# Conditioning tiles issued from ScalarE's queue instead of SyncE's, and half of the look-ahead for the last stage's weights loaded later

## The chip, the cores and the metric

The kernel runs on the 8 NeuronCores of one Trainium2 chip. Every core computes 128 of the 1024 latent tokens (with 8 more on either side), and computes again what it needs of the others; the cores exchange nothing. The metric is device time in microseconds of the slowest core.

## What is computed

Two layers of a diffusion backbone over x (1, 1024, 1024), with a context of 256 tokens and a conditioning vector c. The parts that matter here:

```python
sh1, sc1, g1, sh2, sc2, g2 = split(silu_c @ ada_w[i] + ada_b[i], 6)   # both layers: 12 vectors of 1024
h_lat = rmsnorm(x_lat, norm1_w[i]) * (1 + sc1) + sh1
# layer 0: bidirectional retention over 1024 + 256 tokens, 4 heads; layer 1: centred pooling
x_lat = x_lat + g1 * mixer(h_lat)
x_lat = x_lat + g2 * swiglu(rmsnorm(x_lat, norm2_w[i]) * (1 + sc2) + sh2, ffn_w_in[i], ffn_w_out[i])
```

`ada_w` is 2 x 1024 x 6144 in float32, 50 MB. It is the "conditioning" of the title: every one of its bytes is read by every core, and used in one product with a single vector.

## The kernel before, in words

Everything is float32. A large matmul is made of three products of float32r parts: ScalarE (ACT) rounds an operand into a high part, VectorE (DVE) subtracts it to get the low part, and TensorE (PE) adds high x high, high x low and low x high. Small ones run on float32 directly.

The program is a sequence of phases. Each is a Block with one instruction stream for each engine, and all engines meet at its end. Inside a block the order on each engine is the order written in the code, and only semaphores join the engines. A DMA is issued by the stream in which it stands: a wait ahead of it holds back all that stands behind it in that stream.

- **Conditioning** (`phase_conditioning`): the first 2048 columns of `ada_w` by matmul, RMS statistics of the first half of the tokens, decay weights.
- **Keys** (`phase_keys`): 8 query panels (L915), then 16 units (`UNITS`, two halves of the tokens with 8 key panels each). A unit on PE is 48 products (L929), which the profile shows as 96 or fewer records; after each odd unit from 3 on come the scores of one head (`scores`, L894), and then come 8 "early gates" (L959, a panel each). In unit u ACT copies out the keys of unit u-1 (`copy_keys`, L699), starts two DMAs that swap halves of the keys (L705), and splits the weights of the next unit (`split_w`, L688); DVE rotates the keys of unit u-2 (`rotate`, `add_swapped`), splits (L776), weighs scores (L802), and adds conditioning tiles. The statistics of the second half of the tokens are taken meanwhile: squares (`square_back`, `add_square`), their mean on PE after unit `BACK_MEAN` (L938), the root on ACT and its spread over PE one unit later (L900), and from then on the scaling of that half (`UNIT_SCALED` k-tiles per unit).
- **Mix** (`phase_mix`): 8 more gates (L1094), then for each of 8 k-tiles the mixing of tokens by the retention weights (L1083).
- **Values** (`phase_values`): 16 value panels (L1224), group norms, the output projection (L1247).
- **Layer-0 FFN** (`phase_ffn`): 44 hidden panels (L1343) and 24 output panels (L1355); **pooling** (`phase_pool`); **the last FFN** (`phase_own_ffn`): 66 panels of 512 KB, which come from a ring of `OWN_RING` = 20.

Two streams of data pass through all this. **Weight panels** (`Panels`, 512 KB) go through a ring of `RING` = 5; panel i is issued (L114) once PE is done with panel i-5 (L111). **Conditioning tiles** (`AdaSums`) are the rest of `ada_w`, 42 MB in 80 tiles of 512 KB, 40 in keys and 40 in mix and values: tile m is issued (L205) once DVE has added tile m-4 (keys, `ADA_RING`) or m-6 (mix and values, `LATE_RING`) (L201). DVE multiplies a tile by a scalar of c and adds it up (L217 and L220); after 8 tiles PE turns the sums into columns (L227). `UNIT_TILES` and `MIX_TILES` say how many tiles DVE adds in each unit or k-tile; `tiles_by[u]` is their sum before unit u.

Before the change both streams are issued by SyncE (SP), one behind the other: in keys one panel, then the tiles up to four ahead of what DVE adds in that unit, and so on for 16 units (L663 to L668); in mix the panels up to the first five of the values, then x, then tiles (L1000 to L1002); in values four panels, the last two tiles, then the rest of the panels (L1125 to L1127). In the layer-0 FFN, SP puts two panels of the last stage (1 MB in one DMA) behind each 6 or so of the FFN's, ten times, until its ring of 20 is full (L1282 to L1285).

Of the kernel before, what the change touches and what calls it, by code (L numbers as in the profile page):

```python
# [21 lines left out]
KD = D // P  # L22
# [28 lines left out]
RING = 5  # L51
# [16 lines left out]
OWN_PANELS = PIECES * PIECE_PANELS + IT  # L68
OWN_RING = 20
TOGETHER = 2  # L70
SPLIT = 5
# [15 lines left out]
LATE = PAIRS - EARLY  # L87
UNIT_TILES = (0, 0, 2, 2, 2, 2, 3, 0) + (3, 3, 4, 3, 4, 3, 3, 1)
MIX_TILES = (0, 8, 4, 4, 4, 4, 4, 4)
BACK_SQUARED = (4, KD)  # L90
BACK_MEAN = 1
UNIT_SCALED = (0, 0, 0, 3, 3, 2)
W_RING = 4
# [80 lines left out]
class AdaSums:  # L174
# [22 lines left out]

    def load_to(self, sp, end):
        for m in range(self.loaded, end):
            if m >= self.slots:  # L200
                sp.wait_ge(self.step, self.steps(m - self.slots + 1))  # L201
            n, k = divmod(m, KD)
            at = self.first + 2 * n
            src = self.a["ada_rest"][at:at + 2, k // (KD // 2), :, k % (KD // 2), :].rearrange("c p n -> p c n")
            sp.dma_start(self.ring[:, m % self.slots], src).then_inc(self.arrived[m % self.slots], 16)  # L205
        self.loaded = max(self.loaded, end)
# [391 lines left out]
def phase_keys(nc, a, sem, scope_sb, c):  # L598
# [5 lines left out]
    with ExitStack() as st:  # L604
# [50 lines left out]
        with nc.Block() as block:  # L655
            @block.sync
            def _(sp):
                for dst, name in ((cos_q[:, :, :], "cos_q"), (sin_q[:, :, :], "sin_q"), (cos_row[:, :], "cos_row"),
                                  (sin_row[:, :], "sin_row"), (cos_col[:, :], "cos_col"), (sin_col[:, :], "sin_col")):
                    sp.dma_start(dst, a[name]).then_inc(tables_in, 16)  # L660
                panels.load_to(sp, K0 + 2)

                for u in range(UNITS):  # L663
                    panels.load_to(sp, K0 + u + 3)
                    c.ada.load_to(sp, min(tiles_by[u + 1] + ADA_RING, EARLY * KD))
                panels.load_to(sp, G0 + RING)
                c.ada.load_to(sp, EARLY * KD)
                panels.load_to(sp, G0 + EARLY_GATES + RING)  # L668

            @block.scalar  # L670
            def _(act):
# [63 lines left out]
                for u in range(UNITS):  # L735
                    if u:
                        copy_keys(u - 1)
                        if u < UNITS - 1:
                            split_w(2 * u + 2)
                            split_w(2 * u + 3)  # L740
                    if u <= BACK_MEAN:
                        for k in range(BACK_SQUARED[u - 1] if u else 0, BACK_SQUARED[u]):
                            square_back(k)
# [9 lines left out]
                    if u == UNITS // 2 - 1:  # L753
                        for k in range(KD):
                            split_h(1, k)
                copy_keys(UNITS - 1)
                for t in range(EARLY_GATES):
                    act.wait_ge(panels.done, G0 + t + 1)
                    nc.scalar.activation(c.silu_g[:, t, :], ps[:, t % G_BANKS, 0:WIN], ACT.Silu).then_inc(gated, 1)

            @block.vector
            def _(dve):
# [79 lines left out]
                for u in range(UNITS):  # L842
# [6 lines left out]
                    if 0 < u < UNITS - 1:  # L849
                        split_w(2 * u + 3)  # L850
                    if u <= BACK_MEAN:
                        for k in range(BACK_SQUARED[u - 1] if u else 1, BACK_SQUARED[u]):
                            add_square(k)
# [114 lines left out]
def phase_mix(nc, a, sem, scope_sb, c):  # L968
# [4 lines left out]
    with ExitStack() as st:  # L973
# [23 lines left out]
        with nc.Block() as block:  # L997
            @block.sync
            def _(sp):
                c.panels.load_to(sp, END_KEYS + RING)  # L1000
                sp.dma_start(c.x[:, :, :], a["x"]).then_inc(c.small_in, 16)
                c.late.load_to(sp, (LATE - 1) * KD + LATE_RING)  # L1002
                sp.wait_ge(c.small_in, 6 * 16)

            @block.scalar
            def _(act):
# [3 lines left out]
                def split_turned(k):  # L1010
# [4 lines left out]
                    nc.scalar.activation(ht_hi[:, k % 2, :], turned(k), ACT.Copy).then_inc(ht_high, 1)  # L1015

                for hd in range(2):
                    split_probs(hd)
# [4 lines left out]
                for t in range(EARLY_GATES, VT):  # L1023
                    act.wait_ge(c.panels.done, G0 + t + 1)
                    nc.scalar.activation(c.silu_g[:, t, :], c.ps[:, MIX_BANK + t % 2, 0:WIN], ACT.Silu).then_inc(gated, 1)
                for k in range(KD):
                    for pair in range(2):
                        act.wait_ge(mix_mm, 2 * k + pair + 1)
                        nc.scalar.activation(c.mixed[:, k, 2 * pair:2 * pair + 2, :].rearrange("p h n -> p (h n)"),
                                             summed(pair), ACT.Copy).then_inc(mixed, 1)  # L1030
                    if k + 2 < KD:
                        split_turned(k + 2)
# [70 lines left out]
def phase_values(nc, a, sem, scope_sb, c, next_norm):  # L1103

    ps, panels = c.ps, c.panels
    with ExitStack() as st:
# [15 lines left out]
        with nc.Block() as block:  # L1122
            @block.sync
            def _(sp):
                panels.load_to(sp, V0 + RING + 4)  # L1125
                c.late.load_to(sp, LATE * KD)
                panels.load_to(sp, END_MIX + RING)  # L1127

            @block.scalar
            def _(act):  # L1130
# [14 lines left out]
                for t in range(VT):  # L1145
# [4 lines left out]
                    if t > E and t % E == 2:  # L1150
                        square(t // E - 1)
                root(HEADS - 2)
                square(HEADS - 1)
# [108 lines left out]
def phase_ffn(nc, a, sem, scope_sb, c, norm, next_norm):  # L1262

    ps, panels, x, n, first = c.ps, c.panels, c.x, WIN, FFN0
    with ExitStack() as st:
# [9 lines left out]
        with nc.Block() as block:  # L1275
            @block.sync
            def _(sp):
# [3 lines left out]

                loads = OWN_RING // TOGETHER  # L1282
                for load in range(1, loads + 1):
                    panels.load_to(sp, FFN0 + RING + load * (FFN_PANELS - RING) // loads)
                    c.own_panels.load_to(sp, load * TOGETHER)  # L1285

            @block.scalar
# [433 lines left out]
```

## Time and profile before

| | us |
|---|---|
| median of 2 runs (746.53 and 747.99) | 747.26 |
| the profiled execution, device time | 748.76 |
| its span, slowest core (core 2) | 747.0 |
| spans of the 8 cores | 735.1 to 747.0 |
| mean granted clock of TensorE, core 2 | 0.939 |
| busy in the span: PE / DVE / ACT | 87% / 51% / 31% |

All rows below are of core 2, and their times are microseconds from the start of its span. "PE" rows are matmuls, "DVE", "ACT" and "SPq" rows the other engines' instructions and SyncE's DMA issues. In a row of the timeline the first number is the start, the second the length, xN the merged instructions, and the bracket at the end the idle time before it and what ended it. A clock of 1.00 is 2.4 GHz, one of 0.50 is 1.2 GHz.

### The profile page before, as it was taken

How to read it: one execution, taken by the hardware profiler on the slowest of the kernel's cores; microseconds unless marked ns; L12 is line 12 of the kernel's file. 1: busy time of each engine (PE TensorE's matmuls, PEld its weight loads, DVE VectorE, ACT ScalarE, POOL GpSimd, SP SyncE). 2: the span in 40 equal slices, each digit the busy share in tenths (PEclk: the TensorE clock that was granted, in tenths of full speed). 3: DMA queues.
4: the chain of work that ended last, by engine and by line, in shares of the span. 5: the costliest groups of instructions: out<-in, count | busy, mean ns of one | idle time of the engine just before them, and what ended most of it. 6: DMA issues, size and time to landing. Idle time of an engine off the chain costs nothing. (4 is left out here: it accounts for less than half of the span.)

```text
span 747.0 us, 10481 instructions; the slowest of 8 cores (735.1 to 747.0 us)
## 1 busy us (share of the span) xinstructions
PE 648.5 (87%) x4316; PEld 604.5 (81%) x4316; DVE 383.0 (51%) x515; ACT 229.3 (31%) x397; POOL 49.0 (7%) x37
## 2 busy tenths in 40 slices
PE   3599979999898599699993989899999994799995
PEld 1248979999897599699993979799899894688884
DVE  6935677887776350776403360200000007699995
ACT  3245734441121041112110200200012000788873
POOL 5800000000000000000000000110014002100000
PEclk9789989999999889889997989999999996899998
DMA  8996935869998658997644746799899980399960
GB/s 259 333 283 190 277 66 139 217 184 212 263 285 240 181 181 260 301 305 212 210 114 119 247 155 193 252 282 326 317 320 335 335 320 2 97 325 329 342 231 28
DMA packets 55327, 173.03 MB, mean 232 GB/s; under 512 B 5744, under 2 KB 6384, under 8 KB 49904
## 3 DMA queue, kind: packets, MB, share of 16 engines
q1 hardware_dynamic: 52560, 167.58, 72.2%
q10 hardware_dynamic: 2720, 4.79, 2.4%
q8 instruction: 34, 0.56, 0.3%
q14 instruction: 13, 0.11, 0.1%
HBM read 167.03 MB, written 0.52 MB: 224 GB/s over the span
## 5 line engine op out<-in xcount | busy, mean ns | idle before, releaser
L1343 PE MATMUL ps<-ffn_h,raw 128*128 128x144 f32 x704 | 89.9, 291 | 8.1 <-DMA raw<-in_w_hidden 5.3
L1343 PEld LDWEIGHTS ps<-ffn_h,raw 128*128 128x128 f32 x704 | 88.5, 193 | 9.5 <-DMA raw<-in_w_hidden 6.4
L170 DVE TENSOR_TENSOR own_w_lo<-own_raw,own_w_hi 128x1024 fp32r<-128x1024 f32 x61 | 73.4, 1221 | 9.8 <-ACT own_w_hi L165 8.0
L165 ACT ACTIVATE own_w_hi<-own_raw 128x1024 fp32r<-128x1024 f32 x66 | 69.6, 1058 | 8.8 <-PE ps L1634 4.2
L929 PE MATMUL ps<-h_hi,w_key_hi 128*128 128x320 f32 x256 | 61.0, 320 | 2.1 <-DVE h_lo L772 1.9
L929 PE MATMUL ps<-h_lo,w_key_hi 128*128 128x320 f32 x256 | 59.2, 313 | 0.0
L929 PE MATMUL ps<-h_hi,w_key_lo 128*128 128x320 f32 x256 | 59.0, 312 | 0.0
L1320 DVE TENSOR_TENSOR ffn_u<-ps,ffn_sa 128x144 f32<-128x144 f32 x22 | 6.8, 307 | 87.5 <-PE ps L1343 87.5
L1083 PE MATMUL ps<-probs_hi,h_turned_hi 128*128 128x288 f32 x160 | 48.4, 303 | 0.5 <-issue 0.5
L220 DVE SCALAR_TENSOR_TENSOR late_sums<-late_ring,cs,late_sums 128x1024 f32<-128x1024 f32 x35 | 44.9, 1283 | 7.1 <-DMA late_ring<-in_ada_rest 4.7
L220 DVE SCALAR_TENSOR_TENSOR ada_sums<-ada_ring,cs,ada_sums 128x1024 f32<-128x1024 f32 x35 | 44.9, 1282 | 6.6 <-DMA ada_ring<-in_ada_rest 4.4
L1083 PE MATMUL ps<-probs_lo,h_turned_hi 128*128 128x288 f32 x160 | 47.9, 299 | 0.0
L1083 PE MATMUL ps<-probs_hi,h_turned_lo 128*128 128x288 f32 x160 | 47.8, 298 | 0.0
L1355 PE MATMUL ps<-ffn_u,raw 128*128 128x144 f32 x352 | 44.8, 287 | 1.6 <-DMA raw<-in_w_ffn_out 1.6
L929 PEld LDWEIGHTS ps<-h_hi,w_key_hi 128*128 128x128 f32 x256 | 43.4, 193 | 3.0 <-ACT keys L699 1.6
L1355 PEld LDWEIGHTS ps<-ffn_u,raw 128*128 128x128 f32 x352 | 43.7, 190 | 2.0 <-DMA raw<-in_w_ffn_out 2.0
L1224 PE MATMUL ps<-h,raw 128*128 128x144 f32 x256 | 34.2, 295 | 12.2 <-DMA raw<-in_w_mix 11.4
L929 PEld LDWEIGHTS ps<-h_lo,w_key_hi 128*128 128x128 f32 x256 | 43.7, 192 | 0.0
L1224 PEld LDWEIGHTS ps<-h,raw 128*128 128x128 f32 x256 | 33.2, 197 | 12.6 <-DMA raw<-in_w_mix 11.6
L929 PEld LDWEIGHTS ps<-h_hi,w_key_lo 128*128 128x128 f32 x256 | 43.4, 190 | 0.0
L1615 PE MATMUL ps<-own_w_hi,own_h_hi 128*128 128x512 f32 x88 | 36.1, 410 | 4.5 <-DVE own_h_lo L1545 4.5
L688 ACT ACTIVATE w_key_hi<-raw 128x512 fp32r<-128x512 f32 x32 | 18.5, 623 | 67.7 <-DMA raw<-in_w_mix 58.0
(196 smaller groups left out, 1115.5 us busy)
## 6 DMA issues: line engine op xcount, KB each, us to landing
raw<-in_w_mix SPq DMA_DIRECT2D x72, 512.0 KB, 5.4
own_raw<-in_w_own SPq DMA_DIRECT2D x33, 1024.0 KB, 8.7
raw<-in_w_hidden SPq DMA_DIRECT2D x44, 512.0 KB, 7.1
ada_ring<-in_ada_rest SPq DMA_DIRECT2D x40, 512.0 KB, 7.7
late_ring<-in_ada_rest SPq DMA_DIRECT2D x40, 512.0 KB, 7.2
raw<-in_w_ffn_out SPq DMA_DIRECT2D x16, 512.0 KB, 6.0
first_halves<-in_ada_first SPq DMA_DIRECT2D x4, 1024.0 KB, 15.5
scratch<-keys ACTq DMA_DIRECT2D x32, 128.0 KB, 5.2
```

The lines of the kernel that those rows point to most:

```text
L165: self.nc.scalar.activation(self.hi[:, p % SPLIT, :], self.raw(p), ACT.Copy).then_inc(self.high, 1)
L170: ops.tensor_tensor(self.lo[:, p % SPLIT, :], self.raw(p), self.hi[:, p % SPLIT, :], ALU.subtract).then_inc(done, 1)
L220: self.nc.vector.scalar_tensor_tensor(to, src, self.cs[:, k, 0:1], to, ALU.mult, ALU.add).then_inc(self.step, 1)
L688: nc.scalar.activation(w_hi[:, v % W_RING, :], raw_half(v), ACT.Copy).then_inc(w_high, 1)
L929: mm = nc.tensor.matmul(ps[:, 2 * (u % 2) + b, 0:KCOLS], w[:, v % W_RING, t * P:(t + 1) * P], x[:, k, b * KCOLS:(b + 1) * KCOLS], start=k ...
L1083: mm = nc.tensor.matmul(to, left[:, k % 2, js], right[:, hs, j, :], start=j == 0 and n == 0, stop=j == JT - 1 and n == 2)
L1224: mm = nc.tensor.matmul(ps[:, t % Y_BANKS, 0:WIN], panels.tile(V0 + t, k), c.mixed[:, k, t // E, :], start=k == 0, stop=k == KD - 1)
L1320: nc.vector.tensor_tensor(u[:, i, :], ps[:, (2 * i + 1) % HID_BANKS, 0:n], sa[:, i % 2, :], ALU.mult).then_inc(product, 1)
L1343: mm = nc.tensor.matmul(ps[:, t % HID_BANKS, 0:n], panels.tile(first + t, k), h[:, k, :], start=k == 0, stop=k == KD - 1)
L1355: mm = nc.tensor.matmul(ps[:, HID_BANKS + m % OUT_BANKS, 0:n], panels.tile(i, t - lo), u[:, t, :], start=t == 0, stop=t == IT - 1)
L1615: mm = nc.tensor.matmul(ps[:, i % HID_BANKS, :], tokens[:, k, :], w[:, p % SPLIT, e * 2 * PIECE:(e + 1) * 2 * PIECE], start=k == 0 and n = ...
```

## The change

The tile loads leave SP's stream and stand in ACT's: in keys behind the splits of each unit (and two places behind the last unit), in mix ahead of the first split, between the gates and behind each copy, in values behind the last copy. SP issues panels alone. The number of tiles per unit, the unit of the mean (`BACK_MEAN`) and the units of the scaling (`UNIT_SCALED`) are shifted. In the layer-0 FFN ten instead of twenty of the last stage's panels are issued between the FFN's, and the other ten behind the last of these.

```diff
+OWN_AHEAD = 10
...
-UNIT_TILES = (0, 0, 2, 2, 2, 2, 3, 0) + (3, 3, 4, 3, 4, 3, 3, 1)
+UNIT_TILES = (0, 0, 1, 4, 1, 1, 2, 0) + (3, 3, 4, 3, 4, 3, 3, 3)
 MIX_TILES = (0, 8, 4, 4, 4, 4, 4, 4)
 BACK_SQUARED = (4, KD)
-BACK_MEAN = 1
-UNIT_SCALED = (0, 0, 0, 3, 3, 2)
+BACK_MEAN = 2
+UNIT_SCALED = (0, 0, 0, 0, 3, 3, 2)
...
@@ AdaSums @@
-    def load_to(self, sp, end):
+    def load_to(self, queue, end):
         for m in range(self.loaded, end):
             if m >= self.slots:
-                sp.wait_ge(self.step, self.steps(m - self.slots + 1))
+                queue.wait_ge(self.step, self.steps(m - self.slots + 1))
...
-            sp.dma_start(self.ring[:, m % self.slots], src).then_inc(self.arrived[m % self.slots], 16)
+            queue.dma_start(self.ring[:, m % self.slots], src).then_inc(self.arrived[m % self.slots], 16)
...
@@ phase_keys, sync @@
                 for u in range(UNITS):
                     panels.load_to(sp, K0 + u + 3)
-                    c.ada.load_to(sp, min(tiles_by[u + 1] + ADA_RING, EARLY * KD))
-                panels.load_to(sp, G0 + RING)
-                c.ada.load_to(sp, EARLY * KD)
                 panels.load_to(sp, G0 + EARLY_GATES + RING)
...
@@ phase_keys, scalar, in unit u behind copy_keys(u - 1) and the two split_w @@
-                    if u <= BACK_MEAN:
+                    c.ada.load_to(act, min(tiles_by[u] + ADA_RING, EARLY * KD))
+                    if u < len(BACK_SQUARED):
                         for k in range(BACK_SQUARED[u - 1] if u else 0, BACK_SQUARED[u]):
                             square_back(k)
...
                 copy_keys(UNITS - 1)
+                c.ada.load_to(act, min(tiles_by[UNITS] + ADA_RING, EARLY * KD))
                 for t in range(EARLY_GATES):
+                    if t < EARLY * KD - tiles_by[UNITS] - ADA_RING:
+                        c.ada.load_to(act, tiles_by[UNITS] + ADA_RING + t + 1)
                     act.wait_ge(panels.done, G0 + t + 1)
                     nc.scalar.activation(c.silu_g[:, t, :], ps[:, t % G_BANKS, 0:WIN], ACT.Silu).then_inc(gated, 1)
...
@@ phase_keys, vector @@
-                    if u <= BACK_MEAN:
+                    if u < len(BACK_SQUARED):
...
@@ phase_mix, sync @@
                 c.panels.load_to(sp, END_KEYS + RING)
                 sp.dma_start(c.x[:, :, :], a["x"]).then_inc(c.small_in, 16)
-                c.late.load_to(sp, (LATE - 1) * KD + LATE_RING)
...
@@ phase_mix, scalar @@
+                c.late.load_to(act, LATE_RING)
                 for hd in range(2):
                     split_probs(hd)
...
                 for t in range(EARLY_GATES, VT):
                     act.wait_ge(c.panels.done, G0 + t + 1)
                     nc.scalar.activation(c.silu_g[:, t, :], c.ps[:, MIX_BANK + t % 2, 0:WIN], ACT.Silu).then_inc(gated, 1)
+                    if t >= EARLY_GATES + 2:
+                        c.late.load_to(act, LATE_RING + t - EARLY_GATES - 1)
                 for k in range(KD):
                     for pair in range(2):
...
+                        c.late.load_to(act, min(sum(MIX_TILES[:k + 1]) + 2 * pair + LATE_RING, (LATE - 1) * KD + LATE_RING))
...
@@ phase_values, sync @@
-                panels.load_to(sp, V0 + RING + 4)
-                c.late.load_to(sp, LATE * KD)
                 panels.load_to(sp, END_MIX + RING)
...
@@ phase_values, scalar, after the copy of panel t @@
+                    if t == VT - 1:
+                        c.late.load_to(act, LATE * KD)
...
@@ phase_ffn, sync @@
-                loads = OWN_RING // TOGETHER
+                loads = OWN_AHEAD // TOGETHER
                 for load in range(1, loads + 1):
                     panels.load_to(sp, FFN0 + RING + load * (FFN_PANELS - RING) // loads)
                     c.own_panels.load_to(sp, load * TOGETHER)
+                c.own_panels.load_to(sp, OWN_RING)
```

## Rows read from the trace of the kernel before

**Rows 1.** Busy time by stage: stretch, length, PE, PEld, DVE, ACT, POOL, clock, DMA share, GB/s.

```profile
79.63:158.52 78.89, 71.96 (x484) 70.72 (x482) 60.92 (x91) 40.21 (x74) 0.00 (x0) 0.96 0.69 180
158.52:235.06 76.54, 73.94 (x512) 73.18 (x513) 59.24 (x75) 14.76 (x23) 0.00 (x0) 0.98 0.88 237
235.06:269.63 34.57, 22.87 (x166) 22.16 (x165) 13.23 (x17) 2.34 (x9) 0.00 (x0) 0.90 0.66 206
269.63:376.53 106.90, 98.93 (x736) 98.26 (x737) 56.44 (x44) 23.74 (x36) 0.00 (x0) 0.94 0.76 234
376.53:476.80 100.27, 81.86 (x625) 80.97 (x625) 29.64 (x54) 13.53 (x37) 0.00 (x0) 0.91 0.58 179
476.80:619.61 142.81, 135.29 (x1071) 133.40 (x1071) 11.06 (x35) 18.54 (x46) 16.72 (x13) 0.99 0.92 308
619.61:642.49 22.88, 9.57 (x51) 8.60 (x51) 19.00 (x46) 5.11 (x18) 6.95 (x14) 0.69 0.07 17
```

**Rows 2.** Timeline of PE: rows with idle time before them, and one without.

```profile
99.79 2.29 PE L938 MATMUL ps<-ones_d,keys 128*128 128x1 f32 x10 [4.75 <-DVE keys L809]
...
193.85 4.10 PE L894 MATMUL ps<-q,keys 128*128 128x144 f32 x20 [2.32 <-DVE keys L794]
...
258.97 8.24 PE L959 MATMUL ps<-h,raw 128*128 128x144 f32 x48 [6.30 <-DMA raw<-in_w_mix]
...
315.07 3.55 PE L227 MATMUL ps<-one,late_sums 128*128 128x1 f32 x16 [6.68 <-DVE h_turned_lo L1042]
...
389.18 6.04 PE L1224 MATMUL ps<-h,raw 128*128 128x144 f32 x48
...
410.56 7.55 PE L1224 MATMUL ps<-h,raw 128*128 128x144 f32 x48 [11.42 <-DMA raw<-in_w_mix]
```

**Rows 3.** Waits: engine, line, what it waited for, us in total, times, longest.

```profile
PE ps L959 <- DMA raw<-in_w_mix: 11.0, 3, 6.3
```

**Rows 4.** The same view for SyncE's own queue, L205 (tile loads) in keys.

```profile
SPq L205 <- DVE ada_sums L220: 110.6, 31, 15.7
```

**Rows 5.** Timeline of SyncE: tile loads at the three places before PE's DMA waits.

```profile
250.47 0.38 SPq L205 DMA_DIRECT2D ada_ring<-in_ada_rest  x1
...
290.35 4.18 SPq L205 DMA_DIRECT2D late_ring<-in_ada_rest  x6
...
400.43 1.77 SPq L205 DMA_DIRECT2D late_ring<-in_ada_rest  x2
```

**Rows 6.** Timeline of ACT and DVE in keys and mix.

```profile
94.92 1.29 DVE L776 TENSOR_TENSOR w_key_lo<-raw,w_key_hi 128x512 fp32r<-128x512 f32 x2 [1.48 <-ACT w_key_hi L688]
...
99.65 1.35 DVE L820 TENSOR_TENSOR q<-q,cos_q 128x1152 f32<-128x1152 f32 x1
...
191.84 1.15 ACT L688 ACTIVATE w_key_hi<-raw 128x512 fp32r<-128x512 f32 x2 [7.35 <-DMA raw<-in_w_mix]
...
277.63 0.29 ACT L1025 ACTIVATE silu_g<-ps 128x144 f32<-128x144 f32 x1 [0.30 <-PE ps L1094]
...
299.94 0.75 DVE L217 TENSOR_SCALAR late_sums<-late_ring,cs 128x1024 f32<-128x1024 f32 x1 [19.73 <-DMA late_ring<-in_ada_rest]
```

**Rows 7.** DMA issues of one line: ns min/median/max; landing of L205's tiles.

```profile
L705 ACTq DMA_DIRECT2D scratch<-keys x32: 468/559/1399, 93.0 to 232.3; - x32
...
L205 SPq DMA_DIRECT2D ada_ring<-in_ada_rest x40: 367/368/1401, 76.4 to 250.5; - x40
...
DMA to landing us min/median/max: 4.4/7.4/15.1
```

**Rows 8.** L929 alone in two units (columns as in rows 1); DVE's tile sums.

```profile
121.53:136.12 14.59, 14.34 (x96) 14.07 (x96) 1.00 0.72 162
...
L220 DVE SCALAR_TENSOR_TENSOR ada_sums<-ada_ring,cs,ada_sums 128x1024 f32<-128x1024 f32 x35 | 44.9, 1282 | 6.6 <-DMA ada_ring<-in_ada_rest 4.4
```

**Rows 9.** Groups of the layer-0 FFN: busy, mean ns | idle before, what ended most.

```profile
L1343 PE MATMUL ps<-ffn_h,raw 128*128 128x144 f32 x704 | 89.9, 291 | 8.1 <-DMA raw<-in_w_hidden 5.3
...
L1355 PE MATMUL ps<-ffn_u,raw 128*128 128x144 f32 x352 | 44.8, 287 | 1.6 <-DMA raw<-in_w_ffn_out 1.6
```

## The prediction, made before the changed kernel ran

> **What bounds the kernel now.** I read the stages first. From the keys to the end of the layer-0 FFN PE is busy most of the time, DVE and ACT much less, and the DMA engines are far from full just where PE idles most: 0.66 of their time in the stretch with the early gates, where PE works 22.87 of 34.57 us, and 0.58 in values, 81.86 of 100.27 us [rows 1]. Only in the FFN are they near full (0.92, 308 GB/s). So PE is the bound, and the question is what it waits for. Second, PE's timeline. Its long idle times sit at a few places: 4.75 us for the sum of squares after unit 1, 2.32 before scores, 6.30 in the early gates, 6.68 in mix, 11.42 in values; the bracket names a panel's DMA in two of them and DVE in three [rows 2]. The gates wait three times, 11.0 us in all [rows 3]. Behind such a wait the rows also run slower: 48 gate or value records took 8.24 and 7.55 us where 48 of the same form take 6.04 [rows 2], and the stages with long waits have a mean clock of 0.90 to 0.94, against 0.98 and 0.99 where there are none so long [rows 1].
>
> Third, why the panels are late. SyncE stood 110.6 us in keys waiting for DVE to free a slot for a conditioning tile [rows 4], and every panel behind it stood too. The three worst cases are dated: the last tile of keys was issued at 250.47, and only behind it could the gate panels go that PE missed until 258.97; the first late tiles could go only at 290.35, behind all the panels of mix, and DVE sat 19.73 us until 299.94 for one; the last two went at 400.43, and the next value panel, behind them, ended PE's wait at 410.56 [rows 2, 5, 6]. The 2.32 us are of this kind too: ACT waited 7.35 us for a key panel until 191.84, then split it; DVE's split and rotation stand behind that [rows 2, 6].
>
> **The change part by part.** The sum is made against the profiled execution, 748.76 us.
>
> *Values.* SP issues panels alone; POOL, idle until the FFN [rows 1], is passed nowhere. The wait of 11.42 us goes, and with it 7.55 - 6.04 = 1.5 us of slow records [rows 2]: 12.9. What is late next? The last two tiles are issued by ACT behind copy 15, after a wait for a sum that DVE makes after the first head, some seven panels earlier; landing takes 7.4 us [rows 7], and DVE reaches them only after the fourth head's norm. I cost them at nothing; if uncovered they cost at most one landing, 7.4.
>
> *Mix.* The late tiles go at the block's start instead of 20 us into it, so DVE has its first eight sums (0.75 + 7 x 1.28 = 9.7 us) done before its third split is due, and the 6.68 us go, with about 1.8 of the 3.55 us that the 16 short records took behind it (half the clock) [rows 2, 8]: 8.5. Against that, six tile issues now stand on ACT ahead of its first split. ACT's price of an issue is 0.56 us (468 to 1399 ns), SP's of this very tile 0.37 [rows 7]; I take ACT's own: 3.4 us. The cover is thin: behind its splits ACT came to the second silu 0.30 us before PE had ended that gate [rows 6], and PE's third gate needs the first silu. So 3.4 - 0.3 = 3.1 us are on the path. Later waits on ACT (from the third gate on, each for one more sum) run at DVE's 1.28 us per tile, under the gate's 2.0 (a third of 6.04), and are hidden. Net 5.4; bounds 8.5 and 0 (issues at 1.4).
>
> *Early gates.* The 11.0 us go, and 8.24 - 6.04 = 2.2 us of slow records: 13.2. New: unit 15 adds three tiles where it added one, 2 x 1.28 = 2.6 us on DVE ahead of the last rotations, for which the last scores wait; and ACT, ahead of its first silu, waits for the first sum after these scores: 1.3 + 0.6 us, with PE's fifth gate queued behind that silu. I take both in full: net 8.7; bounds 13.2 and 3 (the last tile landing 5 us later, of 15.1 at worst [rows 7]).
>
> *Keys, units 8 to 15.* PE is busy 73.94 of 76.54 us, at clock 0.98 [rows 1]. Idle 2.6 and about 0.02 x 76.5 = 1.5 for the clock are all that can be won: 4.1. The panels are no longer behind the tiles, so the wait at 191.84 goes. ACT gets three or four issues per unit, 1.7 to 2.2 us, on top of 14.76 us of work in eight units; it then waits for DVE's sums of the unit before. Two units of PE take 14.34 us for L929 [rows 8], and DVE's share is 59.24 of 76.54 us, so DVE ends a unit's sums some microseconds before PE ends the next unit, when ACT is needed for `copy_keys`. I take 3.5; bounds 4.1 and -8 (one microsecond of DVE per unit for a late tile).
>
> *Keys, units 0 to 7.* Idle 78.89 - 71.96 = 6.9 and clock 0.04 x 78.9 = 3.2 bound the gain by 10.1 [rows 1]. Walking it: in unit 0 the first four tile issues delay all that follows on ACT by 4 x 0.56 = 2.2 us, so the low parts for unit 2 come at 94.92 + 2.2 = 97.1 [rows 6] and unit 2, which could have started at about 95.6, starts there and ends at 104.3 (14.34 / 2 = 7.17 per unit). The mean now follows this unit, when the squares are long added: about 1.1 us, half of the 2.29 that it took behind its long wait, so unit 3 runs from 105.4 to 112.6. The root waits on ACT behind a tile load, which waits for DVE's first sum, which stands behind the query rotation, now in unit 2: DVE's squares end at 99.65 + 2.2, its five operations of the unit, which wait for ACT's split, at some 106, the rotation (3 x 1.35 [rows 6]) and the sum at 111, and the reciprocal, behind five operations more of 0.65, at 114: 1.4 us late for the spread. The rest of the way to unit 4 is as before: 121.53 - 99.79 - 2.29 = 19.4 for two units, spread and scores, less 2.1 of slow clock (3.2 without the mean's 1.1), 17.3. So unit 4 starts at 97.1 + 1.1 + 1.4 + 17.3 = 116.9, 4.6 sooner [rows 2, 8]. Three k-tiles of scaling now fall where DVE also weighs scores, and two stand ahead of the second half's split: I take back 1.6 for such short waits. Gain 3.0; bounds 10.1 and 0.
>
> *Layer-0 FFN.* DMA waits are 5.3 + 1.6 = 6.9 us [rows 9]. Ten panels, 5.2 MB, leave a stage that moves 308 GB/s x 142.8 us = 44 MB, so the demand falls by 12% and the engines' 0.92 to about 0.81; I take 5.5, as a 1 MB load still goes in front of a panel five times. The ten panels then move behind the last FFN panel, into the pooling, where DMA is busy 0.07 of 22.88 us [rows 1]; 5.2 MB at 308 GB/s are 17 us. No loss; if they were late the last stage would lose what is left of them, up to 5.
>
> Sum: 12.9 + 5.4 + 8.7 + 3.5 + 3.0 + 5.5 = 39.0, so 748.76 - 39.0 = 709.8. The runs' median, 747.26, is 1.5 below the profiled execution: 708.3, say **708 us**. With all upper bounds (12.9 + 8.5 + 13.2 + 4.1 + 10.1 + 6.9 = 55.7) it would be 691.6, with the lower ones (12.9 - 7.4 + 0 + 3 - 8 + 0 + 0 = 0.5) 747.
>
> **The rivals.**
>
> *VectorE takes the panels' place in keys.* DVE is the next busiest engine there (59.24 of 76.54 us [rows 1]) and its sums now wait for tiles that ACT issues in its own turn, with a landing of up to 15.1 us [rows 7]. For it: four slots, and up to four tiles per unit. Against it: DVE waited only 4.4 us for tiles before [rows 8]. Then keys gain nothing and the gates half: 748.76 - (12.9 + 5.4 + 4.4 + 5.5) - 1.5 = 719.
>
> *It was never the order.* The same bytes move over the same engines, so the panels come no sooner, and only the FFN gains: 748.76 - 5.5 - 1.5 = 742. For it: in keys' second half the DMA share is 0.88. Against it: where PE waited longest it is 0.58 and 0.66 [rows 1], and rows 5 date each wait to an issue, not to a slow transfer.
>
> The Trainium skill ("DMA: Bandwidth & Descriptors", section "Issuing engines are not separate DMA queues") has a rule that speaks for this rival: DMAs started by different engines run on the same 16 DMA engines and interleave, and starting them from several saves only the issuing sequencer's time. By that rule the time would be the 742 of this rival. Rows 4 differ from it: what moves to ACT is 110.6 us of waiting in the issuing queue, not issue time.
>
> *ScalarE is caught in the waits (slower).* ACT issues in order: a load waiting for DVE's sum holds `copy_keys` and `split_w` of the next unit, and PE's next unit waits for both. If the wait outlasts the unit, each costs what the event at 193.85 did: 2.32 idle and about 1.5 of slow records [rows 1, 2], 3.8 us. In all 14 units from 2 on: 53 us. With the rest of the forecast (39.0 - 6.5 = 32.5 gained), 748.76 + 53 - 32.5 - 1.5 = 768. It decides from nine such units on (9 x 3.8 = 34). For it: a full round of a slot (15.1 at worst, and 1.28, 0.56) exceeds two units. Against it: the median round, 7.4 + 1.3 + 0.6 = 9.3 us for four tiles, stays under what a unit with its scores takes (76.54 / 8 = 9.6).
>
> **How the numbers follow.** The forecast has 0.77, its own range 697 to 716 (two thirds of the way to the upper bounds; upward mix at its lower bound and one of the 3 us terms missing). VectorE's place 0.15 (719), never the order 0.04 (742), ScalarE caught 0.04 (768). The range of 697 to 726 holds the first two nearly whole and leaves out the rest. What a measurement can tell from no change is about 2%, 15 us: under 732.3 is faster. The first two give 0.92, less a tail of 0.01: faster 0.91; within 0.05 (the third and the tail); slower 0.04.
>
> **What would show it.** Right: no DMA wait at L1224 and at most 2 us at L959; the first late tile summed within 15 us of mix's start (30.3 before, 299.94 - 269.63); mix starting about 15 us sooner, values' stage about 87 us long; the mean's wait gone and a wait of about 2 us before unit 2; a wait of about 3 us ahead of the third late gate; FFN idle under 2 us; SP's L205 wait gone and ACT's own in its place, mostly ended before PE's unit ends. Wrong: L929 waiting for w_key or keys in most units (ScalarE caught), scores waiting for DVE by over 2 us in each odd unit (VectorE), or panels landing much later than 7 us once tiles of another queue run beside them (never the order).

## The result, and the profile after

The changed kernel took 719.86 us (median of 11 runs) against 749.88 us for the kernel before (10 runs): a ratio of 0.9605 with an interval of 0.9575 to 0.9635, so it is 3.6 to 4.3% faster. Runs in which the cores of a die had a lower granted clock throughout are left out of every ratio here, and a kernel with too few others has none. The profiled execution took 719.86 us; its slowest core is core 4, with a span of 718.0 us (704.5 to 718.0 over the eight), 29.0 less than core 2 before. Its line numbers differ from those before by up to six.

The stages of core 4, cut where those of [rows 1] are cut, with the same columns: first half of keys, second half, early gates, mix, values, layer-0 FFN, pooling, last FFN.

```profile
79.60:159.38 79.78, 71.92 (x482) 70.48 (x482) 58.16 (x90) 40.82 (x75) 0.00 (x0) 0.96 0.69 187
159.38:236.81 77.43, 74.65 (x512) 74.17 (x513) 59.55 (x75) 13.64 (x22) 0.00 (x0) 0.96 0.83 236
236.81:263.31 26.50, 22.16 (x167) 21.70 (x165) 15.25 (x19) 3.29 (x9) 0.00 (x0) 0.93 0.71 230
263.31:367.46 104.15, 97.53 (x737) 96.95 (x737) 56.45 (x44) 23.69 (x37) 0.00 (x0) 0.95 0.75 243
367.46:452.15 84.69, 77.42 (x624) 76.53 (x625) 29.66 (x54) 13.49 (x37) 0.00 (x0) 0.99 0.69 212
452.15:589.38 137.23, 134.97 (x1071) 133.97 (x1071) 11.08 (x35) 18.68 (x46) 16.75 (x13) 0.98 0.89 289
589.38:612.00 22.62, 9.32 (x51) 8.35 (x51) 19.00 (x46) 5.11 (x18) 6.94 (x14) 0.76 0.56 213
612.00:718.00 106.00, 97.81 (x434) 79.77 (x434) 85.13 (x98) 79.62 (x104) 0.00 (x0) 0.95 0.67 234
```

Read length against length with [rows 1]. Values are 15.6 us shorter, early gates 8.1, the FFN 5.6, mix 2.8. Both halves of keys are 0.9 us *longer*, where 6.5 were to be won. The last stage, 106.0 us here, is 104.4 to 106.1 on the single cores of both profiled executions (medians 104.9 before and 105.4 after), so most of its 1.5 is a difference of cores. The pooling's DMA share rose from 0.07 to 0.56 and its length did not: the ten later panels do move there, at no cost.

The timeline of core 4, the rows that answer to [rows 2, 5, 6], in order of time and of three engines. An ACTq row is a run of DMA issues in ScalarE's stream.

```profile
89.34 4.15 ACTq L206 DMA_DIRECT2D ada_ring<-in_ada_rest  x4
...
99.10 1.30 DVE L778 TENSOR_TENSOR w_key_lo<-raw,w_key_hi 128x512 fp32r<-128x512 f32 x2 [1.48 <-ACT w_key_hi L686]
...
99.93 0.87 PE L931 MATMUL ps<-h_hi,w_key_hi 128*128 128x320 f32 x2 [4.89 <-DVE w_key_lo L778]
...
205.48 5.86 ACTq L206 DMA_DIRECT2D ada_ring<-in_ada_rest  x3
...
209.65 1.28 DVE L221 SCALAR_TENSOR_TENSOR ada_sums<-ada_ring,cs,ada_sums 128x1024 f32<-128x1024 f32 x1 [3.40 <-DMA ada_ring<-in_ada_rest]
...
211.45 0.70 ACT L697 ACTIVATE keys<-ps 128x640 f32<-128x640 f32 x1 [6.39 <-DVE ada_sums L221]
...
213.40 5.17 PE L896 MATMUL ps<-q,keys 128*128 128x144 f32 x20 [2.64 <-DVE keys L796]
...
244.83 4.12 PE L896 MATMUL ps<-q,keys 128*128 128x144 f32 x20 [1.98 <-DVE keys L796]
...
252.81 8.08 PE L961 MATMUL ps<-h,raw 128*128 128x144 f32 x64 [1.62 <-ACT silu_g L761]
...
263.27 5.28 ACTq L206 DMA_DIRECT2D late_ring<-in_ada_rest  x6
268.60 2.70 ACT L1009 ACTIVATE probs_hi<-probs 128x1440 fp32r<-128x1440 f32 x2 [7.38 <-issue]
...
276.45 13.78 PE L1099 MATMUL ps<-h,raw 128*128 128x144 f32 x96 [5.33 <-ACT silu_g L1027]
...
279.11 0.75 DVE L218 TENSOR_SCALAR late_sums<-late_ring,cs 128x1024 f32<-128x1024 f32 x1
...
280.48 0.42 ACTq L206 DMA_DIRECT2D late_ring<-in_ada_rest  x1
```

No bracket of PE over 0.3 us between keys and values names a panel's DMA any more, on any core; before, 6.30 and 11.42 us did. New waits stand in their place, all behind ScalarE or VectorE. Two of them have a run of tile issues right ahead: four issues take 4.15 us (89.34), the low parts for unit 2 come at 99.10, PE waits 4.89; six take 5.28 us (263.27), the first split starts at 268.60, and PE's third late gate waits 5.33 for its silu. A single issue takes 0.42 (280.48). The third, 2.64 us before scores (213.40), follows a VectorE that waited 3.40 us for a tile to land (209.65), with ScalarE held behind the same chain (211.45). Three of the eight cores have such a wait, of 1.44 to 2.64 us.

SyncE's waits, columns as in [rows 3], and three groups of the page:

```profile
SPq L115 <- PE ps L931: 147.4, 16, 16.3
```

```profile
L1349 PE MATMUL ps<-ffn_h,raw 128*128 128x144 f32 x704 | 90.1, 292 | 4.5 <-ACT ffn_h L267 2.8
...
L221 DVE SCALAR_TENSOR_TENSOR ada_sums<-ada_ring,cs,ada_sums 128x1024 f32<-128x1024 f32 x35 | 44.9, 1283 | 6.7 <-DMA ada_ring<-in_ada_rest 4.7
...
L1361 PE MATMUL ps<-ffn_u,raw 128*128 128x144 f32 x352 | 44.3, 286 | 0.0
```

SyncE's 110.6 us behind tile slots [rows 4] are gone; it now waits in keys only for PE to free a panel slot, which is what it should wait for. FFN idle fell from 8.1 and 1.6 us to 4.5 and 0.0 [rows 9]. The largest part of what is left is one wait of 2.8 us for ScalarE at the stage's start, which stood there before too; DMA waits are down from 6.9 us to 1.7.

### The profile page after: what moved, and what is told of

The parts are those of the page before. It is cut to its first block and busy times, and to the rows that moved or that the text cites. A ratio compares the mean times of both kernels' runs of the same rounds, so it can differ in the third digit from the quotient of the medians.

```text
span 718.0 us, 10481 instructions; the slowest of 8 cores (704.5 to 718.0 us)
## 1 busy us (share of the span) xinstructions
PE 643.0 (90%) x4316; PEld 600.1 (84%) x4316; DVE 382.6 (53%) x515; ACT 229.8 (32%) x397; POOL 49.1 (7%) x37
## 5 line engine op out<-in xcount | busy, mean ns | idle before, releaser
L1621 PE MATMUL ps<-own_w_lo,own_h_hi 128*128 128x512 f32 x88 | 35.4, 402 | 0.0
L1621 PE MATMUL ps<-own_w_hi,own_h_lo 128*128 128x512 f32 x88 | 35.4, 402 | 0.0
L1314 POOL TENSOR_SCALAR pool_masked_shift<-pool_mask,mod 128x144 f32<-128x144 f32 x8 | 5.0, 649 | 423.6 <-DMA pool_share<-in_share 423.6
## 6 DMA issues: line engine op xcount, KB each, us to landing
first_halves<-in_ada_first SPq DMA_DIRECT2D x4, 1024.0 KB, 15.8
```

What stands on the lines that cost most here:

```text
L1314: nc.gpsimd.tensor_scalar(c.masked_shift[:, k, :], c.mask[:, :], c.part(1, 0)(k), None, ALU.mult).then_inc(c.pool_shifts, 1)
L1621: mm = nc.tensor.matmul(ps[:, i % HID_BANKS, :], tokens[:, k, :], w[:, p % SPLIT, e * 2 * PIECE:(e + 1) * 2 * PIECE], start=k == 0 and n = ...
```

## The experiments

The letters by which expectations name theories belong to the group of kernels that they stand in. Edits are against the changed kernel, unless said otherwise.

**The first tiles back on SyncE.**

```diff
@@ phase_keys, sync @@
                 panels.load_to(sp, K0 + 2)
+                c.ada.load_to(sp, ADA_RING)
@@ phase_mix, sync, ahead of the panels @@
+                c.late.load_to(sp, LATE_RING)
@@ phase_mix, scalar @@
-                c.late.load_to(act, LATE_RING)
```

> The changed kernel, but the ten tile loads that wait for nothing (four in unit 0 of keys, six at the start of mix) are issued by SyncE again, ahead of its panels; all later ones stay on ScalarE. Theory A (ScalarE's in-order issue of the bursts, 4.15 and 5.28 us in the trace of the changed kernel, is what PE waits for before unit 2 and before the third late gate): the waits of 4.89 and 5.33 us shrink to under 1.5 us each, the clock stays high behind them, and the time falls by 9 to 13 us, ratio to before 0.943 to 0.949. Theory B (the wait before unit 2 comes from the to and fro of squares between ScalarE and VectorE, that in mix from the splits): both waits stay within 1 us of where they are, and the ratio stays at 0.958 to 0.963.

One time counts, 727.71 us, against a median of 759.18 before on that chip; it gives no ratio. On this chip TensorE's granted clock was 0.80 to 0.84 all through keys, so only waits are compared. The wait before unit 2 was gone on all eight cores. In mix the silu's wait fell from 5.33 to 1.55 at most, but a panel's DMA took its place, here on core 6:

```profile
274.64 6.12 PE L1100 MATMUL ps<-h,raw 128*128 128x144 f32 x48 [1.54 <-ACT silu_g L1028]
...
288.32 8.68 PE L1100 MATMUL ps<-h,raw 128*128 128x144 f32 x48 [7.56 <-DMA raw<-in_w_mix]
```

Six tiles ahead of the panels make the panels late, and mix (100.9 to 107.4 us) gained nothing.

**The FFN's part alone**, on the kernel before:

```diff
+OWN_AHEAD = 10
...
-                loads = OWN_RING // TOGETHER
+                loads = OWN_AHEAD // TOGETHER
...
+                c.own_panels.load_to(sp, OWN_RING)
```

> The kernel before with one part of the change: ten instead of twenty of the last stage's panels between those of the layer-0 FFN, ten behind them. If the FFN's DMA waits come from the demand of both (forecast 5.5 us of 6.9): the FFN's stage is 4 to 7 us shorter, nothing else moves, ratio 0.990 to 0.995. If the saved time is given back in the pooling or the last stage: ratio 0.998 to 1.002, and the last stage shows waits for own_raw.

0.9941 (0.991 to 0.9973). Its FFN stage, cut as in [rows 1], is 135.0 to 140.1 us on the eight cores (median 136.8); the next kernel, which has the old one, has 140.6 to 148.4 (median 142.1) on the same chip. The last stage is unchanged (104.7 to 106.0, against 104.4 to 106.0).

**The values' part alone**, on the kernel before:

```diff
@@ phase_values, sync @@
-                panels.load_to(sp, V0 + RING + 4)
-                c.late.load_to(sp, LATE * KD)
                 panels.load_to(sp, END_MIX + RING)
@@ phase_values, scalar, after the copy of panel t @@
+                    if t == VT - 1:
+                        c.late.load_to(act, LATE * KD)
```

> The kernel before with one part of the change: in values SyncE issues panels alone, and the last two tiles are issued by ScalarE behind its last copy. If the 11.42 us were panels held behind two tiles in one queue: no DMA wait at the value panels, the stage 12 to 16 us shorter, ratio 0.979 to 0.984. If the transfers themselves were slow (never the order): a DMA wait of several us stays at L1224 and the ratio is above 0.99.

0.981 (0.9752 to 0.9867). The values' stage is 84.7 to 88.8 us, against 96.9 to 99.8 in the kernel above. The medians of the eight cores are 86.8 and 97.7, and no core waits for a value panel's DMA any more. So two DMAs moved out of the panels' way are worth some 11 us by themselves.

**All tile loads in GpSimd's stream**, an idle engine:

```diff
@@ phase_keys, phase_mix and phase_values, a new stream in each, up to its last tile @@
+            @block.gpsimd
+            def _(pool):
+                c.ada.load_to(pool, EARLY * KD)
...
@@ each load in ScalarE's streams @@
-                    c.ada.load_to(act, min(tiles_by[u] + ADA_RING, EARLY * KD))
...
```

> The changed kernel with all 80 tile loads on GpSimd's queue, which has nothing else to do in keys, mix and values; ScalarE issues none. Theory A (what keys and mix fell short of comes from loads standing in ScalarE's order: bursts, and copies held behind a wait for a sum): the waits before unit 2 and the third late gate go, scores wait at most 1 us for VectorE, and the time falls by 10 to 16 us, ratio 0.940 to 0.948. Theory C (VectorE is the bound of keys, whoever issues): the bursts' waits go, but units 8 to 15 still take 76 to 78 us. If an issue on GpSimd is itself slow (no row of this case shows one for such a tile), VectorE waits longer for tiles than the 4.7 us of now, and keys get longer.

747.19 to 802.42 us on the same chip, with no ratio. Cores 4 to 7 show no wait before unit 2, 1.97 us before the last scores, and mix 98.6 to 104.7; of keys' second half nothing can be said, as the clock there was 0.82 to 0.84.

**The mends one by one**, on a chip that grants 1.00 in keys. First the changed kernel again, with no edit:

> The changed kernel again, as the yardstick of the three that follow on the same chip. All theories: ratio to before 0.957 to 0.975, a wait of 2 to 5 us before unit 2 of keys and of 4 to 6 us before the third late gate.

0.9644 (0.9566 to 0.9721): first half of keys 77.4 to 79.9 us, second 71.9 to 78.0, mix 102.8 to 104.0. The intervals of this and the next two kernels overlap, so between these versions the stages tell, not the ratios. Then the four tiles of keys alone on SyncE (the first edit of the first experiment):

> The changed kernel, but the first four tiles of keys, which wait for nothing, are issued by SyncE. Theory A (four issues in a row cost ScalarE 4.15 us, and all of it lands on unit 2): the wait before unit 2 falls under 1 us and units 0 to 7 get 5 to 7 us shorter than in the changed kernel where the clock in keys is 1.00 (about 73 us against 79.6), 2 to 4 us where it is held near 0.81, as there a wait of PE costs less; ratio 0.005 to 0.009 below the changed kernel's. Theory B (squares): no change.

0.9555 (0.9476 to 0.9633). Cores 6 and 7 had a clock of 0.89 in the first half, which took 78.7 and 78.8 us there. On cores 0 to 5 it fell to 74.0 to 74.6 us, and the wait before unit 2 to 0.7 (core 4):

```profile
94.32 0.53 PE L932 MATMUL ps<-h_hi,w_key_hi 128*128 128x320 f32 x2 [0.73 <-DVE w_key_lo L779]
```

Mix was unchanged, as it should be. Then mix's six loads, one behind each of the six splits:

```diff
@@ phase_mix, scalar @@
-                c.late.load_to(act, LATE_RING)
-                for hd in range(2):
-                    split_probs(hd)
-                split_turned(0)
-                for hd in range(2, HEADS):
-                    split_probs(hd)
-                split_turned(1)
+                for n, (split, at) in enumerate(((split_probs, 0), (split_probs, 1), (split_turned, 0),
+                                                 (split_probs, 2), (split_probs, 3), (split_turned, 1))):
+                    split(at)
+                    c.late.load_to(act, n + 1)
```

> The changed kernel, but the six loads at the start of mix stand one behind each of ScalarE's six splits instead of in a row ahead of them. Theory A in its finer form (an issue in a row costs ScalarE 0.9 to 1.0 us, a single one 0.37 to 0.42): the wait before the third late gate falls from 5.3 to 2 to 3 us and mix by 2 to 4 us. If an issue costs 0.9 us wherever it stands: the wait stays at 5 us. Theory D (the first run showed that without ScalarE's delay the last late gates wait for panels behind the tiles, 1 to 7.6 us, at a DMA share of 0.97): the gates' wait for the silu falls, and a DMA wait at L1100 takes its place, so that mix stays within 1 us of the changed kernel's 103.

0.9593 (0.9533 to 0.9653); mix 98.1 to 104.8, median about 100.9 against 103.6. Timeline of core 4, ScalarE and PE:

```profile
255.06 1.42 ACT L1009 ACTIVATE probs_hi<-probs 128x1440 fp32r<-128x1440 f32 x1 [2.08 <-PEq L656]
255.08 1.11 ACTq L206 DMA_DIRECT2D late_ring<-in_ada_rest  x2
256.38 1.39 ACT L1009 ACTIVATE probs_hi<-probs 128x1440 fp32r<-128x1440 f32 x1
256.41 1.33 ACTq L206 DMA_DIRECT2D late_ring<-in_ada_rest  x2
...
262.93 8.08 PE L1096 MATMUL ps<-h,raw 128*128 128x144 f32 x64 [1.54 <-ACT silu_g L1024]
...
271.48 4.50 PE L1096 MATMUL ps<-h,raw 128*128 128x144 f32 x32 [0.48 <-DMA raw<-in_w_mix]
```

The issues at 255.08 run while the split that began at 255.06 is still being worked, and the next split follows without a gap, so they cost nothing. The silu's wait is 1.54 again. That rest is not an issue's: the first 20 records of the stage took 2.38 us here and 3.90 in the changed kernel, so PE comes to the third gate sooner. A panel's DMA takes back 0.5 to 2.2 us in single waits. On four cores (1, 5, 6 and 7) a wait of 1.7 to 4.3 us before the first mixing product is new (0.54 on every core of the changed kernel); on core 6:

```profile
285.58 1.28 DVE L221 SCALAR_TENSOR_TENSOR late_sums<-late_ring,cs,late_sums 128x1024 f32<-128x1024 f32 x1 [5.38 <-DMA late_ring<-in_ada_rest]
286.90 0.37 ACTq L206 DMA_DIRECT2D late_ring<-in_ada_rest  x1
287.32 0.29 ACT L1024 ACTIVATE silu_g<-ps 128x144 f32<-128x144 f32 x1 [6.37 <-DVE late_sums L221]
287.82 0.58 PE L1085 MATMUL ps<-probs_hi,h_turned_hi 128*128 128x288 f32 x1 [4.27 <-issue]
```

The last silu stands on ScalarE behind a tile load, the load behind VectorE's sum, and the sum behind a tile that lands late; the mixing product waits for that silu. This is the rival of ScalarE caught in the waits, in mix instead of keys.

Last, both mends, and the last tile of keys behind the fourth silu of the gates instead of ahead of the first:

```diff
@@ phase_keys, scalar, the gates @@
-                    if t < EARLY * KD - tiles_by[UNITS] - ADA_RING:
-                        c.ada.load_to(act, tiles_by[UNITS] + ADA_RING + t + 1)
                     act.wait_ge(panels.done, G0 + t + 1)
                     nc.scalar.activation(c.silu_g[:, t, :], ps[:, t % G_BANKS, 0:WIN], ACT.Silu).then_inc(gated, 1)
+                    if t == G_BANKS - 1:
+                        c.ada.load_to(act, EARLY * KD)
```

> Three mends together: the first four tiles of keys on SyncE, the six of mix spread behind ScalarE's splits, and the last tile of keys issued behind the fourth silu of the early gates instead of ahead of the first. Theory A: the gates' wait for the silu (1.6 to 1.9 us) goes too, and with the two mends before this the time is 8 to 12 us under the changed kernel's, ratio 0.011 to 0.016 lower. Theory D: only keys and gates gain, 6 to 9 us. Where keys run at a clock of 0.81: 4 to 7 us.

0.9495 (0.9417 to 0.9572), the lowest ratio of all versions, from two executions; its interval just touches that of the changed kernel on the same chip, and the stages agree with the ratio: first half of keys 73.5 to 74.6, gates 23.0 to 25.4, mix 98.2 to 102.8. The second half stays at 71.9 to 79.0.

**What holds keys' second half, and the mean.** The three mends again, as the measure for two others:

> The kernel with the three mends again (first four tiles of keys on SyncE, mix's six first loads spread over the splits, the last tile of keys behind the fourth silu), as the measure for the two others. Both theories: about 0.95 of the kernel before, 711 to 716 us; first half of keys 73 to 75 us, second half 72 to 79 us with waits of 1 to 2.5 us near the fourth of its units on about half of the cores.

This chip was of the other kind. Windows of core 4 in keys, columns as in [rows 1]:

```profile
80.00:120.00 40.00, 40.00 (x253) 40.00 (x252) 27.02 (x41) 22.31 (x41) 0.00 (x0) 0.81 0.65 194
...
160.00:235.00 75.00, 73.63 (x462) 73.31 (x461) 59.15 (x75) 11.85 (x19) 0.00 (x0) 0.82 0.77 208
```

PE has no idle time at all in the first window, and the granted clock is 0.81, between the two levels. 774.58 us against 776.47 for the kernel before, with no ratio: on this chip no gain could be seen. GpSimd's version beside it (the edit above):

> The changed kernel with all 80 tile loads in GpSimd's stream, none on ScalarE. Theory A (what is left in keys' second half is ScalarE held by a load that waits for a slot, so that it comes late to the copy of the keys and to the splits, and that loads queue there behind work): no wait for keys or w_key over 0.5 us from unit 8 to unit 15 on any core, second half 71.5 to 73 us on all eight, the wait before unit 2 and the one for the silu in mix under 2 us; 705 to 713 us, no slower than the three mends. Theory B (the tiles themselves land late, whoever issues them, and VectorE waits for them): waits of 1 to 2.5 us near the fourth unit stay on about half of the cores, second half 72 to 79, and with the gates' last tile as early as may be the time is 712 to 718.

760.97 us, no ratio; no wait for keys or weights over 0.51 us after the start of unit 8 and before the last scores, but neither had the three mends any, so this tells nothing of the two theories. The mean's place, on the three mends:

```diff
-UNIT_TILES = (0, 0, 1, 4, 1, 1, 2, 0) + (3, 3, 4, 3, 4, 3, 3, 3)
+UNIT_TILES = (0, 0, 2, 2, 2, 2, 3, 0) + (3, 3, 4, 3, 4, 3, 3, 1)
-BACK_MEAN = 2
+BACK_MEAN = 1
-UNIT_SCALED = (0, 0, 0, 0, 3, 3, 2)
+UNIT_SCALED = (0, 0, 0, 3, 3, 2)
```

> The three mends with the number of tiles per unit, the unit of the mean and the units of the scaling as they were before the change. If moving the mean by one unit is what shortens the first half of keys (as the prediction's walk has it): the wait of about 4.8 us for the sum of squares after unit 1 is back, the first half is 77 to 79 us instead of 74, and the time 3 to 4 us more than with the three mends. If the tiles' order alone does it: the first half stays at 74 to 75 us and the time is the same within 1 us; with one tile instead of three in unit 15 the wait ahead of the last scores (1.97) goes in either case.

769.51 us, no ratio, so the time tells nothing of the 3 to 4 us expected. But even at 0.81 the wait for the squares is back on all eight cores, 1.5 to 3.4 us, longest on core 3:

```profile
102.03 1.50 PE L941 MATMUL ps<-ones_d,keys 128*128 128x1 f32 x10 [3.39 <-DVE keys L812]
```

The first half is 81.4 to 84.7 us against 79.4 to 79.7 of the three mends. So the move of the mean takes a wait out of it; the edit also puts back the order of the tiles and the scaling, and what these two are worth was not tried alone. The gates are 20.7 to 25.6 against 23.9 to 28.4, which fits the price of three tiles in unit 15.

GpSimd's version once more, on another chip:

> The changed kernel with all 80 tile loads in GpSimd's stream once more, since on the chip of the last call TensorE had a granted clock of 0.81 all through keys, with and without waits, and so the waits of keys' second half were gone in both kernels. On a chip that grants 1.00 there: theory A (ScalarE held by loads) expects no wait for keys or w_key over 0.5 us from unit 8 to unit 15 and a second half of 71.5 to 73 us on all cores, about 709 us; theory B (tiles land late, whoever issues them) expects waits of 1 to 2.5 us near the fourth unit on about half of the cores and a second half up to 79 us, 714 us or more. With a clock of 0.81 again it tells nothing of this.

0.9637 (0.9538 to 0.9735), no lower than the changed kernel's 0.9605. Cores 2 and 3 had about 0.81 in keys again (core 2 is the slowest of the eight); on the six others the second half is 72.0 to 79.3 us. Core 7, the window from 190 to 215 us, then the timeline in it:

```profile
190.00:215.00 25.00, 21.91 (x141) 21.74 (x142) 16.49 (x21) 4.87 (x8) 5.06 (x7) 0.86 0.96 252
```

```profile
207.84 0.75 DVE L218 TENSOR_SCALAR ada_sums<-ada_ring,cs 128x1024 f32<-128x1024 f32 x1 [2.59 <-DMA ada_ring<-in_ada_rest]
209.81 1.28 DVE L221 SCALAR_TENSOR_TENSOR ada_sums<-ada_ring,cs,ada_sums 128x1024 f32<-128x1024 f32 x1 [1.22 <-DMA ada_ring<-in_ada_rest]
...
213.56 5.03 PE L896 MATMUL ps<-q,keys 128*128 128x144 f32 x20 [2.83 <-DVE keys L796]
```

ScalarE issues no tile here, and its own waits no longer end at a tile's sum. VectorE still waits 2.59 and 1.22 us for tiles to land, and scores wait 2.83 for VectorE, as in the changed kernel. The DMA engines are 0.96 busy in these 25 us (1.00 in the same window of the changed kernel). So the second theory stands: in this stretch the tiles land late whoever issues them.

Full engines alone are not the reason. In the changed kernel cores 2 and 4 reach unit 8 within 0.4 us of each other, and both have a share of 1.00 in that window; core 2 has no wait there. Window 190 to 215, and landing of the tiles issued from 190 to 207 (us min/median/max), of core 2 and then of core 4:

```profile
190.00:215.00 25.00, 25.00 (x187) 25.00 (x186) 19.43 (x26) 5.57 (x9) 0.00 (x0) 1.00 1.00 306
DMA to landing us min/median/max: 6.1/6.3/9.5
...
190.00:215.00 25.00, 22.36 (x159) 22.14 (x158) 17.32 (x23) 5.57 (x9) 0.00 (x0) 0.94 1.00 283
DMA to landing us min/median/max: 7.5/7.6/11.1
```

The engines are as busy on both, but core 4's move fewer bytes per us and its tiles take longer. All eight cores have 0.93 to 1.00 there, and three of them wait. Why a tile takes longer on some cores is open.

## Why the prediction was right or wrong

The direction and the main cause were right: panels were held behind tile loads in one queue. Of 39.0 us forecast 29.0 came (spans). The difference lies in mix (2.6 short) and in the two halves of keys (3.9 and 4.4 short); values gave 2.7 more, and the last stage, on another core, lost 1.5. The time, 719.86 us, lies above the forecast's own range (697 to 716), and inside 697 to 726 only because that range was drawn to hold the first rival too.

- **Values**: 12.9 forecast, 15.6 on the profiled cores. Core 2 before was the longest of its eight (97.0 to 100.3); between the medians it is 13.2, and 11 alone by experiment. The wait went; the rest is PE's busy time, which fell by 4.4 us (81.86 to 77.42, at a clock of 0.99 instead of 0.91), where only 1.5 were counted. The last two tiles cost nothing where they stand, as assumed.
- **Early gates**: net 8.7 forecast, 8.1 measured. Both new waits came, at 1.98 (2.6 forecast) and 1.62 (1.9).
- **Mix**: 5.4 forecast, 2.8 measured. The 6.68 us wait went, and the first tile was summed 15.8 us into the stage (15 forecast). The step that failed is the price of an issue: 0.56 us, the median of pairs [rows 7]. Six in a row took 5.28 us, 0.88 each, so the wait at the third late gate is 5.33 instead of 3.1. With the six behind the splits, where they cost nothing, mix fell by 2.7 us in the median. A row for this case had been read: SyncE's six in a row take 4.18 [rows 5], 0.70 each; the single issue beside it, 0.37, was weighed instead.
- **Keys, units 0 to 7**: 3.0 forecast, 0.9 lost. The same term: four in a row took 4.15 us instead of 2.2, the low parts for unit 2 came at 99.10 instead of 97.1, and PE waited 4.89 there instead of about 1.5. With these four issues away from ScalarE, and nothing else changed, the half fell by some 5 us, to 4 below the kernel before (median 78.4, on another chip): the walk of the mean and of the root was sound (its 1.4 us for the spread shows as a wait of 0.9 to 1.5), and its gain was spent on issues. (A unit of PE shows as 48 records or fewer; the 96 of [rows 8] are two units, as the walk reads them.)
- **Keys, units 8 to 15**: 3.5 forecast, 0.9 lost on the core that sets the time, though four of eight cores came to 72.0 us and a fifth to 72.4, and the median fell by 2.4 (74.6 to 72.2). The lower bound had a late tile in it, but as one microsecond of VectorE in every unit. What the runs showed in its place is a tile that lands late near 210 us on three cores: 2.64 us of wait on core 4, then a clock of 0.77 from 205 to 220 us. The tile is late whoever issues it, so this is no price of ScalarE's queue. Such a wait falls on some cores in each execution, and the slowest core counts.
- **FFN**: 5.5 forecast, 5.6 measured, and 0.6% alone. Bytes fell by 10% (289 GB/s x 137.2 us against 44 MB), but the DMA share only from 0.92 to 0.89, not to about 0.81: the waits went without the engines coming free as forecast.

Of the signs, mix began 6.3 us sooner instead of about 15, since keys gave nothing.

The rival of 719 us (VectorE in the panels' place) names nearly the time that came. In part this is luck: its gates, at half, came in full, values gave more, and the first half of keys was lost to issues, of which it says nothing. In part it is right: keys gained nothing on the slowest core, and in one stretch on three of eight cores PE did wait for a VectorE that waited for tiles. "Never the order" (742) is excluded by its sum, and by the values alone: the same bytes in another order are 1.9%. In the one stretch near 200 us it is what happens on some cores: whoever issues the tiles, VectorE waits for them. Beside this stands the Trainium skill ("DMA: Bandwidth & Descriptors", section "Issuing engines are not separate DMA queues"): by its rule another issuing engine saves the initiation alone. The run with GpSimd agrees in this stretch (share 0.96; VectorE waits 2.59 us for a tile there, and 3.40 in the changed kernel); the ratio of 0.981 does not, since what was moved there was a wait ahead of other loads. ScalarE caught in the waits (768) did not come in keys: units 8 to 15 have one such event per slow core, not nine.

What stays open: why issues in a row cost more than single ones; why tiles land later on some cores at the same DMA share; and whether fewer tiles per unit near 200 us would free the second half, which was not tried.

## What to carry to other kernels

A load that waits for a slot should stand in a queue where nothing urgent is behind it; find it by dating each late DMA back to its issue, not to its bandwidth. When loads move to a compute engine, put single ones *behind* its long instructions, where the issue runs beside the work, and never several in a row ahead of something PE needs. Where the DMA share of the very stretch was near 1, another queue did not help; what helped in the FFN, at 0.92, was to move bytes out of the stage, as the last stage's panels were moved into the pooling.

## What had not been expected of the hardware

- The price of an issue depends on what is around it: 0.37 to 0.42 us alone on ScalarE, 0.88 to 1.04 on average in a row of six or four, no delay where it runs beside an activation. GpSimd took 0.72 for each.
- The same stage has another granted clock on another chip. Keys' first half has 1.00 on all eight cores of the three mends on one chip and 0.80 on all eight of the same kernel on another; in GpSimd's last run it is 0.80 on cores 2 and 3 and 1.00 on the six others, in one execution. On the chip with 0.80 throughout the gain of 5% measured on another chip was not to be seen. The cause was not tried. Work without a pause is not enough for it: core 2 of the changed kernel had 1.00 in the window above with PE busy 25.00 of 25.00 us.
